# A hybrid block on eight cores: transition matrix in two parts, key evacuation and two bias loads placed elsewhere

### What is the reference?

```python
    bbar_re = coef_re[..., None] * br - coef_im[..., None] * bi
    bbar_im = coef_re[..., None] * bi + coef_im[..., None] * br
    x_re = jnp.einsum('bsgc,gpc->sbgp', ug, bbar_re)
    x_im = jnp.einsum('bsgc,gpc->sbgp', ug, bbar_im)
    _, _, h_re, h_im = lax.associative_scan(_complex_affine_combine, elems, axis=0)
    y = einsum('sbgp,gcp->bsgc', h_re, c_re) - einsum('sbgp,gcp->bsgc', h_im, c_im)
    ...
    g = jax.nn.gelu(y); return g * jax.nn.sigmoid(g @ w_glu + b_glu)

    # forgetting attention, head h (heads 6 to 11 of the kernel)
    cum = jnp.cumsum(log_f, axis=1)
    bias = cum[q] - cum[k]
    p = softmax(where(causal, q @ k.T + bias, -inf)); o = p @ v
    ...
    x = x + rms_norm(mixed @ w_out, g_post_mix)
    gate, up = split(h @ w_gate_up); x = x + rms_norm((silu(gate) * up) @ w_down, g_post_ffn)
```

### Which lines change?

The real part of `mt` is reported by itself (`mt_re`); the value and the query of VectorE follow, and then the imaginary part (`mt_im`). VectorE's temporaries for it lie in `more` instead of `mb`. The copy to `two` goes from VectorE to ScalarE. TensorE turns the own inputs (`uot`) first, then the real part, half of `dilated_values(2)`, then `two` and the imaginary part, and the other half; the first half of `dilated_values(4)` stands ahead of the own-input matmuls. GpSimd makes the far part of `e1` in one pass of 31 turns instead of passes of 12, 12 and 7, and waits for `mt_im` instead of `q_mm`. VectorE's `key_evac(1, 0)` stands ahead of the last addition into `hs`. On SyncE, the bias rows of heads 10 and 11 are started after 3 of the first ten panels instead of after all ten.

```diff
@@ sync
-            for i in range(10):
+            for i in range(3):
                 sync.dma_start(raw(i), w_panels[i]).then_inc(arrival(i), 16)
             load_bias(4)
             load_bias(5)
+            for i in range(3, 10):
+                sync.dma_start(raw(i), w_panels[i]).then_inc(arrival(i), 16)
             sync.wait_ge(k_evac, 2 * PAIRS)
@@ scalar
-            act.wait_ge(s5_pe, S5_PE["bbt_mm"] + 1)
-            act.wait_ge(s5_pool, S5_POOL["e1_near"] + 1)
-            act.activation(bbt[:].rearrange("p r n s -> p (r n) s"), quarters(7), ACT.Copy).then_inc(s5_act, 1)
-            for a in range(4):
-                act.wait_ge(s5_pe, S5_PE["mb_mm"] + a + 1)
-                ins = act.activation(mb[:, a // 2, 4 * (a % 2):4 * (a % 2) + 4, :], quarters(a), ACT.Copy)
-            ins.then_inc(s5_act, 1)
...
+            transition_copies(0, "mb_re")
+            act.wait_ge(s5_dve, S5_DVE["mt_im"] + 1)
+            act.activation(two[:], mt[:, :, :, (TS - 2) * CH:], ACT.Copy).then_inc(s5_act, 1)
+            act.wait_ge(s5_pe, S5_PE["bbt_mm"] + 1)
+            act.activation(bbt[:].rearrange("p r n s -> p (r n) s"), quarters(7), ACT.Copy).then_inc(s5_act, 1)
+            transition_copies(1, "mb_im").then_inc(s5_act, 1)
@@ vector
-            u1, u2 = (mb[:, r].rearrange("p j (s c) -> p j s c", s=TS) for r in range(2))
+            u1, u2 = (more[:, r, :].rearrange("p (j s c) -> p j s c", j=NJ, s=TS) for r in range(2))
             dve.wait_ge(s5_pool, S5_POOL["bb_set"] + 1)
             tt(u1, a_re, b_re, ALU.mult)
             link(tt(u2, a_im, b_im, ALU.mult))
-            link(tt(m_re, u1, u2, ALU.subtract))
-
+            tt(m_re, u1, u2, ALU.subtract).then_inc(s5_dve, 1)
+            value_low(0, 0, VD_BANK[0])
+            query_low(0)
+            dve.wait_ge(s5_dve, S5_DVE["mt_re"] + 1)
             tt(u1, a_re, b_im, ALU.mult)
             link(tt(u2, a_im, b_re, ALU.mult))
-            link(tt(m_im, u1, u2, ALU.add))
-
-            dve.tensor_copy(two[:], mt[:, :, :, (TS - 2) * CH:]).then_inc(s5_dve, 1)
-
-            value_low(0, 0, VD_BANK[0])
-            query_low(0)
+            tt(m_im, u1, u2, ALU.add).then_inc(s5_dve, 1)
...
             tt(tm[:, 0], zz[:, 0], e1[:, 1], ALU.mult)
             link(tt(tm[:, 1], zz[:, 1], e1[:, 0], ALU.mult))
+            key_evac(1, 0)
             link(tt(hs[:, 1], tm[:, 0], tm[:, 1], ALU.add))
             dve.sem_inc(s5_dve, 1)
-            key_evac(1, 0)
@@ gpsimd
-            pool.wait_ge(q_mm, 1)
+            pool.wait_ge(s5_dve, S5_DVE["mt_im"] + 1)
...
-            at_once = ATT_W // (NJ * near)
-            for at in range(1, P // near, at_once):
-                new = min(at_once, P // near - at)
+            new = P // near - 1
@@ tensor
-            pe.wait_ge(s5_dve, S5_DVE["mt_done"] + 1)
             pe.wait_ge(q_split, 1)
+            for a in range(2):
+                for n in range(2):
+                    last = pe.transpose(ps[:, 7, tok(2 * a + n)], ud[:, n, WINDOW + a * P:WINDOW + (a + 1) * P], ident[:])
+            last.then_inc(s5_pe, 1)
+
+            def transition_turned(r, there):
+                pe.wait_ge(s5_dve, S5_DVE[there] + 1)
+                for a in range(2):
+                    for b in range(4):
+                        last = pe.transpose(ps[:, 2 * r + a, tok(b)], mt[:, r, 4 * a + b, :], ident[:])
+                    last.then_inc(s5_pe, 1)
+
+            pe.wait_ge(s5_act, S5_ACT["ut_done"] + 1)
+            transition_turned(0, "mt_re")
+            dilated_values(2, range(KT // 2))
+
+            pe.wait_ge(s5_act, S5_ACT["two_done"] + 1)
...
+            transition_turned(1, "mt_im")
+            dilated_values(2, range(KT // 2, KT))
...
-            dilated_values(2, range(KT // 2, KT))
             dilated_values(3)
+            dilated_values(4, range(KT // 2))
...
-            dilated_values(4)
+            dilated_values(4, range(KT // 2, KT))
             dilated_values(5)
```

More of the change, by code:

```diff
@@ L102, in before @@
     return out
[L106 to L109, removed]
+S5_PE = before(ug_mm=1, ut_mm=4, uot_mm=1, mb_re=2, bbt_mm=1, mb_im=2, uo_mm=1, xp_mm=1, xo_mm=1, y5_mm=1, gt_mm=1, glu_mm=1)
+S5_ACT = before(ug_done=1, ut_done=1, uot_done=1, two_done=1, bbt_done=1, mb_done=1, uo_done=1, gelu_done=1, gt_done=1, glu_sig=1)
+S5_DVE = before(ud_done=2, mt_re=1, mt_im=1, xp_used=1, start_done=1, xo_used=1, h_done=1, y5_sum=1, glu_sum=1, y5_gated=1, y5_scaled=1)
+S5_POOL = before(bb_set=1, e8_done=1, e1_done=1)
 NORMS = before(ssm=1, dsa=1, fox=1, z=2, x2=2, o=2)
@@ L202, in block_kernel @@
                     [("qw_hi", [P, KT, ATT_W], f32r), ("qw_raw", [P, KT, ATT_W], f32)],
-                    [("decay8", [P, NJ, NC], f32)], [("decay2", [P, NJ, P], f32), ("turn_tmp", [P, ATT_W], f32)],
+                    [("decay8", [P, NJ, NC], f32)], [("decay2", [P, NJ, P], f32)],
                     [("skip", 12 * KB, None), ("qw_lo", [P, KT, ATT_W], f32r)],
@@ L236, in block_kernel @@
                     [("wg", [P, 2, SSM_W], f32), ("row", [P, 2, SSM_W], f32)], [("raw_h", [P, D], f32)])
-        rI = region("gate_region", 2 * KB, [("bbt", [P, 2, 2, P], f32)], [("kf", [P, HALF], f32)],
-                    [("far_tmp", [P, 2, NJ, NC - ST], f32)])
+        rI = region("gate_region", 2 * KB, [("bbt", [P, 2, 2, P], f32)], [("kf", [P, HALF], f32)])
         op_hi, op_lo = rA["op_hi"], rA["op_lo"]
@@ L246, in block_kernel @@
         hid_hi_t, hid_lo_t, hid = (rC[n] for n in ("hid_hi_t", "hid_lo_t", "hid"))
-        decay8, decay2, turn_tmp, zz8 = (rC[n] for n in ("decay8", "decay2", "turn_tmp", "zz8"))
+        decay8, decay2, zz8 = (rC[n] for n in ("decay8", "decay2", "zz8"))
         diag = rC["diag"]
@@ L256, in block_kernel @@
             rH[n] for n in ("sp", "pwb", "ang", "kr", "wp", "bbar", "scr", "wg", "row"))
-        bbt, kf, far_tmp = rI["bbt"], rI["kf"], rI["far_tmp"]
+        bbt, kf = rI["bbt"], rI["kf"]
         more = sb("more", [P, 3, D])
@@ L661, in _, with transition_copies @@
             ins.then_inc(s5_act, 1)
+            def transition_copies(r, made):
+                for a in range(2):
+                    act.wait_ge(s5_pe, S5_PE[made] + a + 1)
+                    ins = act.activation(mb[:, r, 4 * a:4 * a + 4, :], quarters(2 * r + a), ACT.Copy)
+                return ins
+            transition_copies(0, "mb_re")
[4 more added lines that the diff above has]
+            transition_copies(1, "mb_im").then_inc(s5_act, 1)
             act.wait_ge(s5_pe, S5_PE["uo_mm"] + 1)
@@ L1445, in table @@
                     w_re, w_im = (wp[:, r, b, :].unsqueeze(1).unsqueeze(3).to_broadcast((P, 2, NJ, new)) for r in range(2))
-                    times(e[:, :, :, have:have + new], e[:, :, :, 0:new], w_re, w_im, far_tmp[:, :, :, 0:new])
+                    part = more[:, 2, 0:2 * NJ * new].rearrange("p (r j c) -> p r j c", r=2, j=NJ)
+                    times(e[:, :, :, have:have + new], e[:, :, :, 0:new], w_re, w_im, part)
                     have, b = have + new, b + 1
@@ L1452, in _ @@
             table(e1, 1, near)
-            pool.sem_inc(s5_pool, 1)
             def by_turn(a):
                 return a.rearrange("p j (a b) -> p j a b", b=near)
-            pool.wait_ge(q_mm, 1)
+            pool.wait_ge(s5_dve, S5_DVE["mt_im"] + 1)
             e1_re, e1_im = (by_turn(e1[:, r]) for r in range(2))
-            at_once = ATT_W // (NJ * near)
-            for at in range(1, P // near, at_once):
-                new = min(at_once, P // near - at)
[L1463 to L1473, removed]
+            new = P // near - 1
+            shape = (P, NJ, new, near)
+            near_re, near_im = (e1[:, r, :, 0:near].unsqueeze(2).to_broadcast(shape) for r in range(2))
+            far_re, far_im = (e8[:, r, :, 1:1 + new].unsqueeze(3).to_broadcast(shape) for r in range(2))
+            s1, s2 = (by_turn(more[:, r, 0:NJ * new * near].rearrange("p (j c) -> p j c", j=NJ)) for r in range(2))
+            there = slice(1, 1 + new)
+            tt(e1_re[:, :, there], near_re, far_re, ALU.mult)
+            tt(s1, near_im, far_im, ALU.mult)
+            tt(e1_im[:, :, there], near_re, far_im, ALU.mult)
+            link(tt(s2, near_im, far_re, ALU.mult))
+            tt(e1_re[:, :, there], e1_re[:, :, there], s1, ALU.subtract)
+            link(tt(e1_im[:, :, there], e1_im[:, :, there], s2, ALU.add))
             pool.sem_inc(s5_pool, 1)
@@ L1621, in _ @@
             last.then_inc(s5_pe, 1)
[L1622 to L1626, removed]
-            pe.wait_ge(s5_act, S5_ACT["bbt_done"] + 1)
[L1629 to L1635, removed]
+            transition_turned(1, "mt_im")
+            dilated_values(2, range(KT // 2, KT))
+            pe.wait_ge(s5_act, S5_ACT["bbt_done"] + 1)
             for n in range(2):
```

### Where does the old version spend its time?

How to read it: one execution, slowest core, us unless ns; L and a number is a source line. 1 busy time by engine, 2 the same in 40 slices (tenths; PEclk the granted TensorE clock), 3 DMA queues, 4 the chain that set the end, 5 groups by cost and what they waited for, 6 DMA issues and landing times.

```text
span 371.4 us, 5079 instructions; the slowest of 8 cores (365.2 to 371.4 us)
## 1 busy us (share of the span) xinstructions
PE 346.1 (93%) x1890; PEld 299.5 (81%) x1890; DVE 261.4 (70%) x371; ACT 196.6 (53%) x321; POOL 104.2 (28%) x122
## 2 busy tenths in 40 slices
PE   6799995999979999999999999788999999999993
PEld 6678895999969988778999988665688888888882
DVE  3599998299998348754511164887999877777773
ACT  4689582212025645463311154768896666666642
POOL 5799999950248311251300010000000000000000
PEclk9999997999998699999999999999988888888999
DMA  5988300003411310582000199469999999998001
GB/s 87 274 291 286 115 2 0 2 2 133 154 61 52 117 55 3 179 293 98 1 2 0 30 301 362 157 217 291 317 349 334 326 308 337 333 342 299 3 0 57
DMA packets 19133, 60.98 MB, mean 164 GB/s; under 512 B 2328, under 2 KB 4632, under 8 KB 19108
## 3 DMA queue, kind: packets, MB, share of 16 engines
q1 hardware_dynamic: 19108, 60.66, 50.3%
HBM read 60.10 MB, written 0.55 MB: 163 GB/s over the span
## 4 chain that ended last, share of the span: by engine, by line
PE 64%; DVE 18%; DMA 8%; issue 4%; ACT 3%; SPq 2%; DVEq 0%; ACTq 0%
PE ps L1509 18%; PE ps L1510 17%; PE ps L1511 17%; DMA fb<-cum_scratch 4%; DMA xt<-x_t 4%; PE ps L1537 3%; DVE tm L895 2%; DVE mb L895 2%; PE ps L1747 1%; DVE hs L895 1%; DVE zz L1047 1%; DVE slot_lo L895 1%; DVE mt L895 1%; PE ps L1625 1%; PE ps L1760 1%
## 5 line engine op out<-in xcount | busy, mean ns | idle before, releaser
L1371 POOL TENSOR_TENSOR k_lo<-kf,k_hi 128x512 fp32r<-128x512 f32 (+2 forms) x11 | 16.8, 1530 | 90.8 <-ACT k_hi L624 90.8
L1509 PE MATMUL ps<-slot_hi,op_hi 128*128 128x384 f32 (+1 forms) x120 | 41.7, 348 | 0.0
L1510 PE MATMUL ps<-slot_lo,op_hi 128*128 128x384 f32 (+1 forms) x120 | 40.7, 339 | 0.0
L1511 PE MATMUL ps<-slot_hi,op_lo 128*128 128x384 f32 (+1 forms) x120 | 40.6, 338 | 0.0
L1509 PE MATMUL ps<-op_hi,kw_hi 128*128 128x512 f32 (+2 forms) x96 | 37.0, 386 | 2.8 <-DVE kf L895 2.8
L1510 PE MATMUL ps<-op_lo,kw_hi 128*128 128x512 f32 (+2 forms) x96 | 35.8, 372 | 0.0
L1511 PE MATMUL ps<-op_hi,kw_lo 128*128 128x512 f32 (+2 forms) x96 | 35.6, 371 | 0.0
L996 DVE SCALAR_TENSOR_TENSOR vs<-ps,rn,vs 128x384 fp32r<-128x384 f32 x14 | 8.6, 616 | 24.3 <-ACT vs L600 24.0
L895 DVE TENSOR_TENSOR split_a<-panel_raw,split_a 128x1024 fp32r<-128x1024 f32 x21 | 24.9, 1218 | 1.0 <-ACT split_a L724 1.0
L624 ACT ACTIVATE k_hi<-kf 128x512 fp32r<-128x512 f32 (+2 forms) x12 | 6.8, 562 | 35.0 <-DVE kf L895 35.0
L895 DVE TENSOR_TENSOR pt<-ps,pt 128x512 fp32r<-128x512 f32 (+1 forms) x24 | 14.3, 621 | 13.6 <-ACT pt L685 13.4
(11 more groups left out here) (345 smaller groups left out, 971.2 us busy)
## 6 DMA issues: line engine op xcount, KB each, us to landing
panel_raw<-w_panels SPq DMA_DIRECT2D x30, 512.0 KB, 9.5
more<-w_panels SPq DMA_DIRECT2D x14, 512.0 KB, 11.7
raw_d<-w_panels SPq DMA_DIRECT2D x14, 512.0 KB, 10.8
raw_m<-w_panels SPq DMA_DIRECT2D x7, 512.0 KB, 10.3
xt<-x_t SPq DMA_DIRECT2D x6, 512.0 KB, 14.4
kw_raw<-w_k SPq DMA_DIRECT2D x6, 512.0 KB, 3.4
fb<-cum_scratch SPq DMA_DIRECT2D x6, 512.0 KB, 6.7
raw_h<-w_panels SPq DMA_DIRECT2D x5, 512.0 KB, 12.1
```

The lines of the kernel that those rows point to most:

```text
L1371: return pool.tensor_tensor(out, a, b, op)
L1509: pe.matmul(out, w_hi, x_hi, start=first, stop=False)
L1510: pe.matmul(out, w_hi, x_lo, start=False, stop=False)
L1511: return pe.matmul(out, w_lo, x_hi, start=False, stop=last)
```

### How fast was the old version?

| | before |
|---|---|
| median of 3 runs | 373.69 us (371.79 to 374.32) |
| profiled execution: time | 373.19 us |
| profiled execution: span of its slowest core | 371.4 us |
| TensorE matmul busy | 346.1 us (93%) |
| VectorE busy | 261.4 us (70%) |
| ScalarE busy | 196.6 us (53%) |
| GpSimd busy | 104.2 us (28%) |
| granted TensorE clock, mean of that core | 0.936 |
| chain that ended last: PE, DVE, DMA | 64%, 18%, 8% |

### What was predicted before the run?

TensorE was taken to bound the kernel nearly everywhere; 3.8 + 1 + 1 + 0.5 = 6.3 us gained, about 1 us given back, so 373.7 - 5.3 = 368.4 us, range 364 to 373 us.

### What happened to the run time?

Change in run time: -1.5%.

The changed kernel takes 367.78 us (median of 4 runs, 366.89 to 369.19), the kernel before 373.37 us (median of 4, its three first runs among them). The ratio is 0.985, with a 95% interval of 0.9825 to 0.988: 1.5% or 5.6 us faster. The profiled execution of the changed kernel took 367.12 us; its slowest core's span is 365.3 us.

The account below looks back on a forecast made before the run.

Parts of the forecast that it names:

- The 3.8 us wait taken as gone: TensorE's wait for the query's low part, behind the matrix's imaginary half on VectorE; query first removes all 3.8 us.
- 1 us from the granted clock behind the wait: In the 12 us behind that wait the clock was 0.73; up to 3.2 us of TensorE's time returns, 1 us counted.
- 1 us from the key evacuation: TensorE waits 2.3 us for an evacuation behind a 3.29 us addition; placed ahead, some 3 us sooner, 1 us counted.
- 0.5 us from the bias rows: Bias of head 10: long in flight, but VectorE waits only 0.78 us and TensorE was busy; 0.5 us counted.
- the delayed panels have room: The panels delayed by the earlier bias rows were said to have room; no loss counted for them.
- About 1 us given back by a later wait or clock: Of the 6.3 us sum, about 1 us was expected to be lost to a lower clock or later wait.
- the 5.3 of the forecast: Whole kernel: the net gain forecast, 373.7 - 5.3 = 368.4 us.
- The rival: Late imaginary part: prefix matmuls and S5 chain slip 2 to 3 us, about 376 us; slower by over 1%: 0.07.

Follow-up runs that it names:

- the matrix part alone: Changed kernel with key evacuation and both bias rows back in their old places; cores' mean span 359.8 us against 360.6 for the kernel before (-0.8 ± 0.4).

### Why was the prediction right, and where it was not?

The main cause is that TensorE no longer stands for the S5 transition matrix. That wait was 2.3 to 4.5 us, depending on the core, and is at most 0.9 us now; TensorE reaches the prefix matmuls (`ps<-ut,mb`, the first that use the finished matrix) 5.5 us further on in its work. On a core with the full wait (core 1) three pieces went together: 4.5 us of waiting, transposes at the lower clock behind it (16 of them took 3.34 us, at full clock 1.91), and 0.7 us of waiting for ScalarE's copy `bbt`, the turned last two steps of the matrix.

The third piece has a cause that the prediction has no step for. In the kernel before, that copy could not start before GpSimd had finished the near part of its table `e1`; it started 0.14 to 0.15 us behind it on six of eight cores, and on three of them this set when the prefix matmuls began. The change drops that wait. In the changed kernel, on core 0, the copy starts at 59.00 us, 2.1 us before the near part ends, and the prefix matmuls begin 3.4 us after the copy's start. So, as an estimate from these times, about 2.3 us of the 5.5 would be missing if the wait had been kept; no run takes it apart from the rest of the matrix part.

Most of the 5.5 us would be lost again without the other two edits. With the matrix part alone the cores gained 0.8 us, with all three edits 4.2 us, on cores with a mean granted clock of at least 0.965; the kernel's time fell by 5.6 us.

**The 3.8 us wait taken as gone.** Right in size. The reason was half right: I named the query's low part, on which the wait was booked. With only value and query put first on VectorE, TensorE waited 3.6 us for the copy of the matrix's last two steps instead, and the time did not change (+0.2 ± 0.5 us). The matrix itself was a releaser as well, and had to be handed over in two parts, with TensorE's steps in another order.

**1 us from the granted clock behind the wait.** As a gain by itself this step failed. In the kernel before, with the wait filled by matmuls nobody uses, the clock stayed at 1.00 and the transposes took 1.91 us instead of 3.34, but TensorE then stood 1.2 us for the copy `bbt` and the kernel gained nothing (+0.5 ± 0.5 us). The prediction did not have that next wait. In the changed kernel it is gone too, so there the faster transposes are part of the 5.5 us; how much of them reached the end is not shown. The 0.73 from which the step was worked out was also the lowest of the eight cores; the others had 0.88 to 1.00.

**1 us from the key evacuation.** Too small. Put back behind the addition in the changed kernel, it costs 1.9 us in the mean of the cores, and TensorE's wait becomes 4.7 us instead of 2.7. The sooner TensorE comes, the more this edit is worth: the chain of VectorE sets when the evacuation is possible.

**0.5 us from the bias rows.** The direction was right, the size low for the slow cores. I read the one core of the page, with 0.78 us; three others waited 1.1 to 1.4 us, and a core that waits takes up to 2.4 us longer until the MLP's input is turned (42.3 against 39.9 us). Alone the edit gave 0.6 us in the mean and 1.8 us at the 90th percentile, in the changed kernel 0.6 and 1.0. That the delayed panels have room was right: that stretch took 39.6 us on every core.

**About 1 us given back by a later wait or clock.** Given back was more. Of the 5.5 us at the prefix matmuls 3.3 were left at the S5 output with all three edits, and 1.6 with the matrix part alone. VectorE's chain there started 3.2 us sooner on core 4 but 1.4 of them were gone when it took up the own inputs. It shows in VectorE's timeline of the changed kernel, core 4, with GpSimd's below (the same sum and scans took 0.96 and 3.98 us before):

```profile
67.49 2.18 DVE L902 TENSOR_TENSOR zz<-tm 128x768 f32<-128x768 f32 x1
...
73.25 4.86 DVE L1051 TENSOR_TENSOR_SCAN zz<-decay,zz 128x768 f32<-128x768 f32 x2
```

```profile
66.99 1.87 POOL L1375 TENSOR_TENSOR more<-e 128x992 f32<-128x992 f32 x1
68.93 5.91 POOL L1375 TENSOR_TENSOR e<-e,more 128x992 f32<-128x992 f32 x2
```

The one wide pass of GpSimd for the table `e1`, which the change made out of three, runs beside them; that it is what slowed them is read from these rows and not tested. So wrong sizes cancelled in part: too little given back, too little for the evacuation and the bias rows. That 367.8 us was measured where 368.4 was forecast is in part luck: the cores at the higher clock gained 4.2 us and not the 5.3 of the forecast. The rival, that the imaginary half of the matrix comes so late that the prefix matmuls slip by 2 to 3 us, did not come: TensorE waited at most 0.9 us for the copy behind it on any core.

**What stays open.** What ScalarE's dropped wait for GpSimd's near table is worth by itself was not run. 1.0 us of the 4.9 us between the medians of the two profiles arises in the MLP, without a known cause. The slowest core of the kernel before reached the prefix matmuls 3.0 us later than the median core (68.9 and 65.9 us), so that part of the 5.6 us may be that one execution's luck. Why a wait of 1.25 us at the bias row costs 2.4 us until the MLP was not traced: 1.0 us of it is TensorE's longer wait for the exponentials.

### What carries over to other kernels?

A wait is booked on the last of its releasers. Before an edit speeds that one up, look when the next one would have let go: here it was 1.0 us sooner, and the query alone brought nothing. When one engine gets ahead by 5 us, list the waits behind it with their second releasers and move those too: the matrix part alone brought 0.8 us, the bias rows alone 0.6, and these two with the evacuation 4.2. Look through a diff for waits that it drops, also those that only guard shared scratch memory: here such a wait held a copy until 62.0 us that started at 59.0 in the changed kernel. And read a wait of a broadcast load on all cores: the core that the page shows was the mildest of the four that had one.

### What did the runs show of the hardware?

A VectorE product or sum with both inputs in SBUF stood still while a GpSimd instruction that had begun before it ran on. With the split of the third key weights put sooner, GpSimd's `kw_lo` ran from 95.10 to 98.47 us, and VectorE's pair of products beside it ended at 99.55 us, 1.1 us behind it; such a product takes 1.22 us. In the changed kernel the sum `hs` took 2.71 us: `kw_lo` ended at 104.5 us, the sum at 105.6 us. The other sum `hs` of this chain, with GpSimd idle, took 1.23 us. It looks like blocking and not like a shared rate: in both cases VectorE ends about one undisturbed instruction after GpSimd ends. The blocked time is booked as the duration of the VectorE instruction, not as idle time before it.

The Trainium skill, page "SBUF — State Buffer", section "Who interferes with whom", says that a VectorE instruction with two SBUF inputs contends with a GpSimd instruction that reads SBUF, and that the port pair the two share is an exclusive lock. The traces agree, with the 5.33 us of that pair and the 2.71 us of the sum. What the place of a 3.3 us GpSimd instruction is worth shows in the same run: beside the pair of products it cost VectorE 2.2 us (5.33 against 3.14), no longer beside the sum it gave back 1.5 us (2.71 against 1.22).

The granted clock fell to its lower level behind TensorE's wait. On the slowest core of the kernel before it was 0.50 (1.2 GHz of 2.4) from 60 to 66 us, just behind a wait of 3.8 us, and 0.73 in the mean of 60 to 72 us; on the two cores whose wait was 2.3 and 2.4 us it was 1.00 in that stretch. In the changed kernel's profile it was 1.00 there. On core 1, with a wait of 4.5 us, it was 0.94, and 1.00 when 14 small matmuls filled most of the wait; there the 16 transposes took 1.91 us instead of 3.34.
